# Order of the weight loads in a mixture of experts: down of e-1 ahead of up of e

### What does this kernel compute?

```python
u2 = x * (1 + sc2) + sh2                      # 1024 + 32 tokens, D_MODEL = 1024
ffn = hier_moe(u2, ...)                       # each token goes to 2 of 16 experts
# for each expert e, over its tokens:
hg = u @ w_exp_gate[e]                        # 1024 x 512
hu = u @ w_exp_up[e]                          # 1024 x 512
act = silu(hg) * hu * comb[e]
out = out + act @ w_exp_down[e]               # 512 x 1024
```

### What does the change do?

In the loop over experts the load of down of e-1 moves from behind up of e to ahead of it. The order was gate(e), up(e), down(e-1), and is gate(e), down(e-1), up(e). Buffers, waits, engines' programs and the bytes that are moved stay as they are.

```diff
-            def load_gate_up(e):
-                for name, split in (("gate", GUC // 2), ("up", GUC)):
+            def load_wide(e, *names):
+                for name in names:
+                    split = GUC // 2 if name == "gate" else GUC
                     sp.wait_ge(s_wl.sem, s_wl.at(GUC * (e - 1) + split))
                     sp.dma_start(ew[name][:, :, :], a[f"w_exp_{name}"][ds(e, 1), :, :].rearrange("o (k p) f -> p (o k) f", p=P)).then_inc(s_gu_w[name].sem, s_gu_w[name].unit)
...
             load_down(0)
-            load_gate_up(1)
+            load_wide(1, "gate", "up")
             with sp.Fori(2, NE) as e:
-                load_gate_up(e)
+                load_wide(e, "gate")
                 load_down(e - 1)
+                load_wide(e, "up")
             load_down(NE - 1)
```

### What did one profiled run look like?

How to read it: one execution, slowest core, us unless ns; L and a number is a source line. 1 busy time by engine, 2 the same in 40 slices (tenths; PEclk the granted TensorE clock), 3 DMA queues, 4 the chain that set the end, 5 groups by cost and what they waited for, 6 DMA issues and landing times. The chain is left out here.

```text
span 1397.2 us, 21109 instructions
## 1 busy us (share of the span) xinstructions
PE 1207.8 (86%) x7009; PEld 919.5 (66%) x7010; DVE 745.0 (53%) x1250; ACT 580.6 (42%) x849; POOL 136.9 (10%) x129
## 2 busy tenths in 40 slices
PE   5799899997899978679991599999999999999672
PEld 3699787875455567238761487777878787778530
DVE  3357534332566657345546775887531554773157
ACT  2546432110455544123234254776522444763133
POOL 0000000000000000002441100110000000100154
PEclk8799899999899999879995699999999999999986
DMA  9985921167966749975324695999621666682293
GB/s 330 359 290 208 348 97 63 68 235 265 339 246 225 298 102 337 279 236 157 123 93 149 226 318 205 386 390 388 211 101 60 233 233 240 235 299 97 86 379 126
DMA packets 101742, 316.44 MB, mean 226 GB/s; under 512 B 12813, under 2 KB 21501, under 8 KB 95002
## 3 DMA queue, kind: packets, MB, share of 16 engines
q1 hardware_dynamic: 84570, 272.92, 56.1%
q0 software_dynamic: 6432, 23.33, 4.7%
q10 hardware_dynamic: 10672, 19.29, 3.7%
HBM read 281.22 MB, written 101.41 MB: 274 GB/s over the span
## 5 line engine op out<-in xcount | busy, mean ns | idle before, releaser
L2569 DVE TENSOR_TENSOR e_downl<-e_wd,e_downh 128x1024 fp32r<-128x1024 f32 x64 | 74.1, 1221 | 68.5 <-ACT e_downh L2458 68.5
L2635 PE MATMUL e_psY<-e_downh,e_hTh 128*128 128x512 f32 x224 | 93.2, 416 | 14.3 <-DVE e_hTl L2590 14.2
L2458 ACT CAST e_downh<-e_wd 128x1024 fp32r<-128x1024 f32 x64 | 62.5, 1049 | 74.4 <-DMA e_wd<-in_w_exp_down 74.4
L2635 PE MATMUL e_psG<-e_uph,e_xTh 128*128 128x512 f32 x224 | 90.8, 405 | 0.0
L2635 PE MATMUL e_psG<-e_gateh,e_xTh 128*128 128x512 f32 x224 | 90.2, 403 | 0.2 <-issue 0.2
L2636 PE MATMUL e_psG<-e_gateh,e_xTl 128*128 128x512 f32 x224 | 89.4, 399 | 0.0
L2637 PE MATMUL e_psG<-e_gatel,e_xTh 128*128 128x512 f32 x224 | 89.2, 398 | 0.0
L549 PE MATMUL n_psA<-n_wh,u_h 128*128 128x512 f32 (+1 forms) x216 | 88.1, 408 | 0.4 <-DVE n_wl L808 0.4
L2637 PE MATMUL e_psG<-e_upl,e_xTh 128*128 128x512 f32 x224 | 88.5, 395 | 0.0
L2636 PE MATMUL e_psG<-e_uph,e_xTl 128*128 128x512 f32 x224 | 88.5, 395 | 0.0
L2636 PE MATMUL e_psY<-e_downh,e_hTl 128*128 128x512 f32 x224 | 88.4, 395 | 0.0
(11 more groups left out here) (400 smaller groups left out, 2585.7 us busy)
## 6 DMA issues: line engine op xcount, KB each, us to landing
e_wg<-in_w_exp_gate SPq DMA_DIRECT2D x16, 2048.0 KB
e_wu<-in_w_exp_up SPq DMA_DIRECT2D x16, 2048.0 KB
e_wd<-in_w_exp_down SPq DMA_DIRECT2D x16, 2048.0 KB, 13.7
out_k_s<-in_cache_win_k SPq DMA_DIRECT2D x8, 4088.0 KB, 21.4
out_v_s<-in_cache_win_v SPq DMA_DIRECT2D x8, 4088.0 KB, 34.9
a_wring<-in_w_ada SPq DMA_DIRECT2D x16, 1024.0 KB
scratch_y<-e_y ACTq DMA_DIRECT2D x56, 256.0 KB
n_wr<-in_w_in SPq DMA_DIRECT2D x20, 512.0 KB
```

Source lines behind the costliest of these rows:

```text
L2458: nc.scalar.copy(w["down"][H_][:, k, :], ew["down"][:, k, :]).then_inc(s_dh.sem, s_dh.unit)
L2569: nc.vector.tensor_tensor(w["down"][L_][:, k, :], ew["down"][:, k, :], w["down"][H_][:, k, :], ALU.subtract).then_inc(s_dl.sem, s_dl.unit)
L2635: nc.tensor.matmul(dst, left[H_], right[H_], start=first, stop=False)
```

### How long did it take before?

| what | value |
|---|---|
| median of 3 runs | 1394.39 us (1393.62 to 1394.97) |
| profiled execution: its own time, span | 1399.21 us, 1397.2 us |
| busy in the span: PE, DVE, ACT | 1207.8, 745.0, 580.6 us |
| PE busy from 850 to 900, 900 to 950 and 950 to 1000 us | 46.91, 48.49, 49.05 of 50 us |
| DMA share and rate from 900 to 950 us | 1.02, 377 GB/s |
| DMA share and rate from 1050 to 1100 us | 0.37, 122 GB/s |
| PE waits for the low half of the hidden rows (e_hTl), 775 to 1320 us | 14.2 us, 12 times |
| gate loads issued at (us) | 864.30, 881.75, 902.07, 919.93, 940.29, 957.99, 995.92, 1087.58, 1125.41, 1162.99, 1201.35, 1218.97 |

### What was predicted before the run?

TensorE sets the pace in the experts' stage, but a loop of down and up loads and splits was to slow one-tile runs: 1394.4 + 23 + 6 - 2 - 8 = 1413 us, range 1400 to 1426.

### What happened to the run time?

Run time went up by 2.5%.

The changed kernel takes 1429.33 us (median of 4 runs, 1427.28 to 1432.66), against 1394.01 us (1393.0 to 1394.97) for the kernel before: a ratio of 1.0254, with a 95% interval of 1.0233 to 1.0276. It is slower by some 35 us. The forecast was slower, 1413 us with a range of 1400 to 1426, so the time lies above the range.

A forecast was written before the change was run, and what follows sets the result against it.

The forecast's parts named there:

- One-tile experts lose, the others gain: Experts' stage: runs of one-tile experts lose 23 and about 6 us; experts with two or more tiles gain about 8 us.
- The other outcome that was forecast: One-tile runs: TensorE's slack absorbs up's later landing, only the two-tile gain is left, about 1386 us; chance of faster 0.09.
- The gain at experts with two or more tiles: Down lands before it is wanted; TensorE gets back under 2 us each time, about 8 us over six such experts.
- the length of the loop: One-tile rounds: from down buffer free through landings and splits to free again, about 24 us against some 19 us now.
- the loss of a one-tile round: Each full loop in the run from 864 to 958 us was charged 4.8 us, four times.
- The first is VectorE: End of a one-tile round: VectorE ends some 1.5 us after ScalarE's split of down, and only that frees the down buffer.
- Up's landing: One-tile rounds: up lands about 15 us after the down buffer came free, from at least 8.9 us plus 6.4 us.
- The first late round: Start of the run from 864 us: a first loop that loses about 3.5 us, ahead of four full ones.
- the term of 23 us for the long run: One-tile run from 864 to 958 us: 3.5 + 4 x 4.8 = 23 us lost.
- The short one-tile run: The short run of one-tile experts from 1201 us loses about 6 us.
- The 2 us of slack: Experts' stage: TensorE's small slack takes 2 us off the loss.
- The queue ran dry: One-tile rounds: the gate load alone does not fill the load queue during the wait, so it runs dry in each round.

### Why was the prediction right in direction and too small?

**The main cause.** The changed kernel takes 1429.33 us against 1394.01 us. The loss comes from the stretches where each expert has one tile. There the load of up of the next expert is held back twice: it stands behind SyncE's wait for the down buffer, and then behind down's 2 MB. In the long run of such experts, from the gate load at 864 us on, the change cost 31.1 us (131.6 to 162.7 us between the same two gate loads). With only the wait put ahead of up's load, and the transfers in their old order, this stretch took 149.7 us, 18.1 more than before. With two raw down buffers (down's low part left out of the product), so that no wait for a down buffer stands ahead of up's load, it took 130.3 us in the old order and 145.9 us in the new one, so the order of the bytes alone cost 15.5 us. The two add up to 33.6, close to the 31.1 of both together; they need not add exactly, since both act on the same rounds.

**"One-tile experts lose, the others gain" held.** With the new order (gate, down, up) in the one-tile runs alone the kernel took 1440.28 us, with the new order everywhere else 1385.26 us, against 1396.58 us for the kernel before in the same series. The other outcome that was forecast, that TensorE's slack absorbs up's late landing, did not come: TensorE waits 25.1 us for the split up matrix, where it did not wait for it before.

**The gain at experts with two or more tiles was forecast as 8 us, and was about that.** The distances between loads give 9.1 us: 6.3 over four such experts, 1.6 each, and 2.8 ahead of the long run. The time of the kernel with the new order only outside the one-tile runs gives 11.3 us, with an interval of 6 to 13. ScalarE had idled about 9 us for down at each of the four, and that is gone, but TensorE got only 1.6 us of it back. The forecast had taken the gain from TensorE's own waits and not from ScalarE's, and this was right.

**The step that failed is the length of the loop, and with it the loss of a one-tile round.** The forecast named the loop "down buffer free, down and up land, up split, down split, down buffer free". It put the loop at 24 us and charged 4.8 us a round. Down loads were issued at 894.98, 920.74, 946.44, 972.19 and 997.90 us: 25.7 us a round, against 19.0 before, so 6.8 us a round, 27.1 us over four rounds where 19.2 were forecast. Two things made it short.

The first is VectorE. The forecast let it end 1.5 us behind ScalarE's split of down. It needs 4.63 us for each of the two matrices where ScalarE needs 3.9, and when the splits follow each other without a gap it falls behind: it ended 2.6 us later, and from up's landing to the next down load it is 10.4 us in place of 9.3, which is 1.1 us a round. The trace of the kernel before had this, in a round without a gap (first ScalarE, then VectorE):

```profile
900.47 3.91 ACT L2451 CAST e_uph<-e_wu 128x1024 fp32r<-128x1024 f32 x4
904.41 3.91 ACT L2458 CAST e_downh<-e_wd 128x1024 fp32r<-128x1024 f32 x4
```

```profile
906.96 4.63 DVE L2569 TENSOR_TENSOR e_downl<-e_wd,e_downh 128x1024 fp32r<-128x1024 f32 x4
```

VectorE ends there at 911.59, 3.3 us behind ScalarE. In the round that the forecast read, ScalarE idled 2.54 us between the two splits, and VectorE ended 1.8 us behind it.

The second is rounding. Up's landing was 8.9 + 6.4 = 15.3 us, which is what was measured, but 15 was put; the sum of 24.3 became 24, and the 4.8 us that were charged are a little less than 24 less 19. Together this is some 0.8 us a round. The first late round cost 4.6 us where 3.5 was put, and the end of the stretch gained 0.5. So the term of 23 us for the long run was 31.1 us.

**The short one-tile run was put at 6 us and cost 10.9.** It is a first late round and one full loop as well. From the gate load that starts it to its second down load it took 32.8 us in place of 29.2, 3.5 more. The loop behind that, between the down loads at 1256.06 and 1281.76 us, took 25.7 us where the kernel before took 18.3, 7.4 more.

**The 2 us of slack that TensorE was to give back do not show.** The loop does not pass through TensorE, so slack there takes nothing off it. With only half of each down matrix loaded the kernel took 1405.13 us and its rounds 22.4 us on average, while TensorE had the same matmuls: TensorE followed the loads.

So the term that failed is the loss of the one-tile runs, 29 us forecast and 42.0 us measured. The mechanism was right, and the slack that was taken off it was not there.

**The queue ran dry, as forecast.** From 880 to 960 us the kernel before moved 386 GB/s at a DMA share of 1.03; the changed one, from 880 to 983 us, 281 GB/s at 0.75. The page "DMA: Bandwidth & Descriptors" of the Trainium skill says in its rules for kernel authors that a DMA is to be issued early and its semaphore waited for late. This case agrees: with up issued 17.5 us behind gate in place of 5, ScalarE's wait for up rose from 3.7 to 54.0 us over the kernel. The same page, under its section on queues, rings and completion order, states that each DMA engine takes the descriptors of a ring in order. The landings agree: with two raw down buffers, an up load issued 4.3 us behind a down load landed 17.4 us after its issue, against 12.0 us in the kernel before, where the down load was issued behind it.

### What carries over to other kernels?

Order the loads of a queue that waits for buffers in program order by when each buffer comes free, and behind that by which load is wanted first. In this kernel a wait that ends late, put ahead of another load, cost 18.1 us, and 2 MB wanted later, put ahead, 15.5 us. Where experts differ in their number of tiles, the same order gains at one kind and loses at the other, so price each kind by the distance of its loads. Here the new order everywhere but in the two one-tile runs took 1385.26 us, 0.7% less than the kernel before; where these runs lie was fixed for these tokens, and a choice made from the routing was not tried. When the wait and the landing close a loop, add it up with the slower of the two engines that free the buffer, and give it no slack of engines that are not in it.

### What was not expected of the hardware?

TensorE fell to half its clock in some of the new waits. The timeline of TensorE in the changed kernel, behind a wait of 4.67 us:

```profile
938.38 0.80 PE L2637 MATMUL e_psG<-e_uph,e_xTh 128*128 128x512 f32 x1 [4.67 <-DVE e_upl L2565]
...
941.54 0.63 PE L2638 MATMUL e_psG<-e_uph,e_xTl 128*128 128x512 f32 x1
941.97 0.63 PE L2639 MATMUL e_psG<-e_upl,e_xTh 128*128 128x512 f32 x1
...
944.09 0.39 PE L2639 MATMUL e_psG<-e_upl,e_xTh 128*128 128x512 f32 x1
944.31 0.40 PE L2637 MATMUL e_psG<-e_uph,e_xTh 128*128 128x512 f32 x1
```

The views of two stretches behind it (length, then busy us of TensorE, its weight loads, VectorE, ScalarE and GpSimd, then granted clock, DMA share, GB/s):

```profile
938.40:943.40 5.00, 5.00 (x12) 3.94 (x13) 5.00 (x5) 5.00 (x6) 0.00 (x0) 0.50 0.46 171
944.00:950.00 6.00, 5.90 (x28) 4.55 (x27) 4.76 (x7) 2.84 (x6) 0.00 (x0) 1.00 0.45 136
```

The granted clock was 1.00 in the 3.7 us ahead of this wait, 0.82 on average in the wait, then 0.50 (1.2 GHz) for 5 us and 1.00 (2.4 GHz) again; matmuls start 0.43 us apart and then 0.23. Behind a wait of 2.70 us, at 886.92 us, it was 1.00 up to 895.6 us. TensorE's busy time rose by 15.6 us (1207.8 to 1223.4) with the same work, 10.5 us of it in the long one-tile run, where the mean granted clock fell from 1.00 to 0.93. The page "TensorE: Matmul & The Clock Gate" of the Trainium skill, in its part on the clock gate, has these two levels, and the trace agrees. The clock is no separate cause of the loss here: in the long one-tile run the loop of loads and splits adds up to 25.7 us without TensorE. But TensorE's busy share, 86% before and after, hides the loss. That the clock would cost nothing in another place was not tried.

Two loads issued within 0.6 us of each other landed later with up first. In the kernel with the wait ahead of up and the transfers in their old order, up went first and down landed 16.1 to 17.3 us after the wait's end. In the changed kernel down goes first, and up landed after 15.3 us. Both have 2 MB. What sets this 1 to 2 us stays open.
